# Streaming encoder step on one core: the next memory head's key and value units placed around the scores, the first weight unit placed ahead of the norm, memory rows prepared inside the output projection

## The diff under test

It does five things. (1) In the memory stage the key unit and the value unit of the next head go to TP banks instead of ACC banks; TensorE runs the first after the sums of squares of the present head's queries and the second after its scores. The turn of the sample's probabilities goes from a TP bank to an ACC bank, and the splits of the weights move with the units. (2) `first_unit` at the start of both mixers and of the dense part runs the first weight unit row tile by row tile as the tiles are prepared; the sums of squares stand between its two halves, the spreading of the root behind them, in TP banks. (3) At the memory stage the first head's key and value units stand around the sums of squares in the same way. (4) The memory rows are squared, normalised and turned inside the output projection: TensorE turns them ahead of its last unit. (5) The small chain on `lru_lambda` runs ahead of the token tiles (layer 0) and within the dense part (layer 1), and the state rows are turned after the first third of the dense part; several loops are unrolled for it.

```diff
@@ -471,14 +471,40 @@
             def norm_sums():
                 t.skip("sq_sum", C - 1)
                 pe.wait_ge(s["sq_sum"], t.next("sq_sum").n)
+                square_sums()
+
+            def square_sums():
                 bank = open_tp()
                 for tt in range(TT):
                     mm = nc.tensor.matmul(bank[0:rows(tt), tt:tt + 1], SQ[:, tt * P:tt * P + rows(tt)], ones[:, 0:1],
                                           start=True, stop=True)
                 mm.then_inc(s["tp_ready"], 1)
 
-            def norm_statistics():
-                norm_sums()
+            def first_unit():
+
+                done = [t.next("sq_sum").n for c in range(C)]
+                wh, wl = (unit3(w) for w in weights())
+                for m in range(2):
+                    bank = open_acc()
+                    for c in range(C):
+                        if m == 0:
+                            pe.wait_ge(s["sq_sum"], done[c])
+                        for h in range(2):
+                            cols = slice(h * HALF, (h + 1) * HALF)
+                            mm = product(bank[:, h, 0:HALF], (wh[:, c, m * P:(m + 1) * P], wl[:, c, m * P:(m + 1) * P]),
+                                         (XH[:, c, cols], XL[:, c, cols]), c == 0, c == C - 1)
+                    mm.then_inc(s["acc_ready"], 1)
+                    if m == 0:
+                        square_sums()
+                pe.wait_ge(s["diag"], t.next("diag").n)
+                for tiles in (range(4), (4,)):
+                    bank = open_tp()
+                    for tt in tiles:
+                        n, at0 = rows(tt), (tt % 4) * P
+                        mm = nc.tensor.matmul(bank[:, at0:at0 + n], ones[0:n, :], SQT[0:n, tt * P:tt * P + n], start=True, stop=True)
+                    mm.then_inc(s["tp_ready"], 1)
+
+            def norm_broadcast():
...
@@ -727,11 +755,8 @@
                 for n in range((layer + 1) * len(A_AT) - 2, (layer + 1) * len(A_AT)):
                     pe.wait_ge(free_a(n), n // 2 + 1)
                 features((YH, YL), C, lambda c: pe.wait_ge(s["mixed"], PAIRS * layer + c + 1))
-                for u in range(3):
+                for u in range(2):
                     features((YH, YL))
-                norm_statistics()
-
-
                 pe.wait_ge(s["mem_normed"], t.next("mem_normed").n)
                 for pair in range(4):
                     bank = open_tp()
@@ -740,21 +765,29 @@
                             mm = nc.tensor.transpose(bank[:, (c * 2 + mt) * P:(c * 2 + mt + 1) * P],
                                                      MEM[:, mt, (pair * 2 + c) * P:(pair * 2 + c + 1) * P], ident[:, :])
                     mm.then_inc(s["tp_ready"], 1)
+                features((YH, YL))
                 pe.wait_ge(s["tp_free"], t.last("tp", 4))
+                def memory_unit():
+                    wh, wl = (unit3(w) for w in weights())
+                    bank = open_tp()
+                    for mt in range(2):
+                        cols = slice(mt * P, (mt + 1) * P)
...
+                        for c in range(C):
+                            mm = product(bank[:, mt * UW:(mt + 1) * UW], (MTH[:, c, cols], MTL[:, c, cols]),
+                                         (wh[:, c, :], wl[:, c, :]), c == 0, c == C - 1)
+                    mm.then_inc(s["tp_ready"], 1)
+
+                memory_unit()
+                norm_sums()
+                memory_unit()
+                norm_broadcast()
                 for i in t.loop(2, **PER["mem", "pe"]):
                     for head in range(2):
-                        for kv in range(2):
-                            wh, wl = (unit3(w) for w in weights())
-                            bank = open_acc()
-                            for mt in range(2):
-                                cols = slice(mt * P, (mt + 1) * P)
-                                for c in range(C):
-                                    mm = product(bank[:, mt, 0:UW], (MTH[:, c, cols], MTL[:, c, cols]),
-                                                 (wh[:, c, :], wl[:, c, :]), c == 0, c == C - 1)
-                            mm.then_inc(s["acc_ready"], 1)
+                        more = 2 * i + head + 1 < MEM_HEADS
                         features((XH, XL))
                         pe.wait_ge(s["mk"], t.next("mk").n)
                         pe.wait_ge(s["mc_in"], t.next("mc_in").at(0, 32))
+                        pe.wait_ge(s["tp_free"], t.last("tp", 4))
                         for src in (MF, MC[:, :, 0, :]):
                             bank = open_tp()
                             for dc in range(2):
...
@@ -770,6 +803,8 @@
                                 mm = nc.tensor.matmul(bank[0:rows(tt), tt:tt + 1], (SQ, SQT)[dc][:, tt * P:tt * P + rows(tt)],
                                                       ones[:, 0:1], start=dc == 0, stop=dc == 1)
                         mm.then_inc(s["tp_ready"], 1)
+                        if more:
+                            memory_unit()
                         pe.wait_ge(s["mq_lo"], t.next("mq_lo").n)
                         bank = open_acc()
                         for tt in range(4):
@@ -791,11 +828,12 @@
                                 mm = nc.tensor.transpose(bank[:, tt * P:(tt + 1) * P], PM[:, tt, mt * P:(mt + 1) * P], ident[:, :])
                             mm.then_inc(s["tp_ready"], 1)
                         pe.wait_ge(s["pms"], t.next("pms").n)
-                        bank = open_tp()
+                        bank = open_acc()
                         for mt, turn in enumerate((nc.tensor.matmul, nc.tensor.transpose)):
-                            mm = turn(bank[:, mt * NEW:(mt + 1) * NEW], SQT[0:NEW, mt * P:(mt + 1) * P], ident[0:NEW, 0:NEW])
-                        mm.then_inc(s["tp_ready"], 1)
-                        pe.wait_ge(s["tp_free"], t.last("tp", 4))
+                            mm = turn(bank[:, 0, mt * NEW:(mt + 1) * NEW], SQT[0:NEW, mt * P:(mt + 1) * P], ident[0:NEW, 0:NEW])
+                        mm.then_inc(s["acc_ready"], 1)
+                        pe.wait_ge(s["tp_free"], t.last("tp", 2 if more else 4))
+                        pe.wait_ge(s["acc_free"], t.last("acc", 2))
                         for dc in range(2):
                             bank = open_acc()
                             for which, (b, cols, n) in enumerate(((0, slice(0, SEQ), SEQ), (1, slice(SEQ, T), NEW))):
...
-
-                def ffn_piece(tiles):
+
+                def ffn_piece(tiles, first=False):
                     for pair in range(tiles // 2):
-                        features((XH, XL))
+                        if first and pair == 0:
+                            first_unit()
+                        else:
+                            features((XH, XL))
                         features((XH, XL))
                     pairs = [t.next("hidden").n for pair in range(tiles // 2)]
                     features((YH, YL), tiles, lambda c: pe.wait_ge(s["hidden"], pairs[c // 2]))
@@ -821,14 +860,14 @@
                         features((YH, YL), tiles)
 
                 if layer == 0:
-                    for i in t.loop(2, **PER["dense", "pe"]):
-                        ffn_piece(8)
-                    ffn_piece(6)
+                    ffn_piece(8, True)
                     pe.wait_ge(s["outc"], layer + 1)
                     bank = open_acc()
                     for c in range(C):
                         mm = nc.tensor.transpose(bank[0:8, c // 4, (c % 4) * P:(c % 4 + 1) * P], OUTC[:, c, :], ident[:, :])
                     mm.then_inc(s["acc_ready"], 1)
+                    ffn_piece(8)
+                    ffn_piece(6)
                 else:
 
                     pe.wait_ge(s["earlier"], 1)
...
             def output_projection(row, to=XH):
-                for i in t.loop(2, **PER["out", "act"]):
-                    for u in range(2):
-                        for f, m in enumerate(unit_tiles()):
-                            prepare(m, i * 4 + (2 * u + f), row, to)
-                t.skip("tp", 1)
-                if to is XH:
-                    t.skip("acc", 1)
+                for u in range(4):
+                    for f, m in enumerate(unit_tiles()):
+                        prepare(m, 2 * u + f, row, to)
+                    if row % ROWS == R_NMEM and u == 1:
+                        memory_squares(row // ROWS)
+                    if row % ROWS == R_NMEM and u == 2:
+                        memory_turned(row - R_NMEM)
+                if row % ROWS != R_NMEM:
+                    t.skip("tp", 3 if to is XH else 1)
+
+            def memory_squares(layer):
+                act.wait_ge(s["mem_in"], 32 * (layer + 1))
...
+                split_high()
+                act.wait_ge(s["tp_ready"], t.next("tp").n)
+                split_high()
+                t.skip("tp", 2)
+                t.skip("acc", 1)
                 for i in t.loop(2, **PER["mem", "act"]):
                     for head in range(2):
```

(125 more changed lines are left out.)

95 lines of the change are left out of this document (27 added, 68 removed).

## What the kernel has to compute

```python
def rms_norm(x, g):
    y = x * lax.rsqrt(jnp.mean(x * x, axis=-1, keepdims=True) + EPS)
    return y * g

def memory_kv(mem, g_in, w_k, w_v, g_k):          # prompt's memory; the sample's keys and values come from a cache
    m = rms_norm(mem, g_in)
    k = rms_norm((m @ w_k).reshape(B, M, MEM_HEADS, MEM_HEAD_DIM), g_k)
    v = (m @ w_v).reshape(B, M, MEM_HEADS, MEM_HEAD_DIM)
    return k, v

def memory_attention(h, mem_k, mem_v, w_q, g_q, w_o):
    q = rms_norm((h @ w_q).reshape(B, L, MEM_HEADS, MEM_HEAD_DIM), g_q)
    s = jnp.einsum('blhd,bmhd->bhlm', q, mem_k) * (MEM_HEAD_DIM ** -0.5)
    p = jax.nn.softmax(s, axis=-1)
    o = jnp.einsum('bhlm,bmhd->blhd', p, mem_v).reshape(B, L, D_MODEL)
    return o @ w_o

def layer(l, x, ...):
    h = rms_norm(x, norm_mix[l])
    ...                                            # h @ w_in, RG-LRU, latent attention -> mixed
    x = x + mixed @ w_out[l]
    x = x + memory_attention(rms_norm(x, norm_mem[l]), mem_k, mem_v, w_mq[l], mq_head_norm[l], w_mo[l])
    hf = rms_norm(x, norm_ffn[l])
    x = x + (swiglu(hf, ...) if l % 2 == 0 else moe_swiglu(hf, ...))
```

## Where the time went without the edit

| | before |
|---|---|
| time, median of 3 (range) | 3135.9 us (3129.58 to 3138.05) |
| the profiled execution: time / span | 3138.45 us / 3136.7 us |
| TensorE matmul busy | 2792.0 us (89%) |
| VectorE busy | 1973.3 us (63%) |
| ScalarE busy | 1378.6 us (44%) |
| chain that ended last, by engine | TensorE 70%, VectorE 17%, ScalarE 8% |
| granted TensorE clock, mean | 0.932 |

### Its profile

How to read it: one execution, slowest core, us unless ns; L and a number is a source line. 1 busy time by engine, 2 the same in 40 slices (tenths; PEclk the granted TensorE clock), 3 DMA queues, 4 the chain that set the end, 5 groups by cost and what they waited for, 6 DMA issues and landing times.

```text
span 3136.7 us, 43483 instructions
## 1 busy us (share of the span) xinstructions
PE 2792.0 (89%) x17912; PEld 2556.5 (82%) x17912; DVE 1973.3 (63%) x3318; ACT 1378.6 (44%) x1938; POOL 315.5 (10%) x457
## 2 busy tenths in 40 slices
PE   2999699988888999999899789999788889999996
PEld 1999677778878999999899777788688868888884
DVE  4667567765544443435676667765554579889987
ACT  1344256652332221213334246654333357777772
POOL 4000133310000000000000033330000100000001
PEclk9999899988978999999899889998798889999998
DMA  4422200002312222222222200002232389999995
GB/s 128 139 81 71 50 18 18 1 27 83 108 55 73 67 86 85 81 81 81 62 68 81 58 18 18 10 7 91 71 103 68 118 306 384 385 391 388 388 380 184
DMA packets 219142, 385.25 MB, mean 123 GB/s; under 512 B 34486, under 2 KB 156406, under 8 KB 218944
## 3 DMA queue, kind: packets, MB, share of 16 engines
q1 hardware_dynamic: 202640, 329.80, 30.0%
q0 software_dynamic: 16304, 52.66, 4.8%
HBM read 352.99 MB, written 29.44 MB: 122 GB/s over the span
## 4 chain that ended last, share of the span: by engine, by line
PE 70%; DVE 17%; ACT 8%; issue 2%; DMA 1%; POOL 1%; DVEq 0%; ACTq 0%; POOLq 0%
PE ACC L437 19%; PE ACC L439 19%; PE ACC L438 19%; PE TP L437 3%; PE TP L438 3%; PE TP L439 3%; ACT P L1156 2%; DVE XC L1558 1%; DVE WL L1380 1%; DVE PTL L1408 1%; ACT SQT L1156 1%; PE TP L921 1%; ACT PM L1258 1%; ACT WH L974 1%; PE TP L791 1%
## 5 line engine op out<-in xcount | busy, mean ns | idle before, releaser
L437 PE MATMUL ACC<-XH,WH 128*128 128x288 f32 x1984 | 589.0, 297 | 3.5 <-DVE WL L1380 3.5
L439 PE MATMUL ACC<-XH,WL 128*128 128x288 f32 x1984 | 591.7, 298 | 0.0
L438 PE MATMUL ACC<-XL,WH 128*128 128x288 f32 x1984 | 590.2, 297 | 0.0
L2074 DVE TENSOR_TENSOR WL<-MW,WH 128x2048 fp32r<-128x2048 f32 x192 | 436.9, 2289 | 75.7 <-ACT WH L1314 75.7
L974 ACT ACTIVATE WH<-RAW 128x2048 fp32r<-128x2048 f32 (+1 forms) x129 | 238.1, 1846 | 456.1 <-PE ACC L439 451.2
L1314 ACT ACTIVATE WH<-MW 128x2048 fp32r<-128x2048 f32 x192 | 367.9, 1917 | 144.6 <-PE ACC L439 93.1
L1380 DVE TENSOR_TENSOR WL<-RAW,WH 128x2048 fp32r<-128x2048 f32 (+1 forms) x129 | 284.0, 2202 | 152.7 <-ACT WH L974 152.5
L437 PEld LDWEIGHTS ACC<-XH,WH 128*128 128x128 f32 x1984 | 375.0, 189 | 5.7 <-DVE WL L1380 5.4
L438 PEld LDWEIGHTS ACC<-XL,WH 128*128 128x128 f32 x1984 | 375.2, 189 | 0.0
L439 PEld LDWEIGHTS ACC<-XH,WL 128*128 128x128 f32 x1984 | 373.9, 188 | 0.0
L437 PE MATMUL ACC<-YH,WH 128*128 128x288 f32 x864 | 257.9, 298 | 5.6 <-DVE YL L1408 3.9
(11 more groups left out here) (487 smaller groups left out, 6204.5 us busy)
## 6 DMA issues: line engine op xcount, KB each, us to landing
MW<-in_moe_w_dram SPq DMA_DIRECT2D x192, 1024.0 KB, 8.1
RAW<-in_w_in_dram SPq DMA_DIRECT2D x36, 1024.0 KB
RAW<-in_ffn_w_dram SPq DMA_DIRECT2D x30, 1024.0 KB
dispatched<-ZT POOLq DMA_DIRECT2D x4, 2048.0 KB, 17.8
RAW<-in_w_out_dram SPq DMA_DIRECT2D x8, 1024.0 KB
RAW<-in_w_mk_dram SPq DMA_DIRECT2D x8, 1024.0 KB
RAW<-in_w_mv_dram SPq DMA_DIRECT2D x8, 1024.0 KB
RAW<-in_w_mq_dram SPq DMA_DIRECT2D x8, 1024.0 KB
```

The source lines that it names most:

```text
L437: nc.tensor.matmul(out, a[0], b[0], start=first, stop=False)
L438: nc.tensor.matmul(out, a[0], b[1], start=False, stop=False)
L439: return nc.tensor.matmul(out, a[1], b[0], start=False, stop=last)
L2074: v.tensor_tensor(low, MW[raw_place(PLACE[key])][:].rearrange("p j n -> p (j n)"), high.bitcast(F32), ALU.subtract)\
```

## A guess before measuring

The prediction took TensorE, its standstills and its clock behind them, as the bound. Idle time removed, less weight splits, plus clock: 90 - 10 + 30 = 110 us, so 3026 us, between 2985 and 3070.

## On the chip

Run time went down by 3.6%.

| | before | after |
|---|---|---|
| time, median of 4 (range) | 3136.98 us (3129.58 to 3149.82) | 3024.86 us (3018.93 to 3033.35) |
| ratio, 95% interval | | 0.964 [0.9601, 0.968] |
| the profiled execution: time / span | 3138.45 us / 3136.7 us | 3033.35 us / 3031.6 us |
| matmul busy (17912 matmuls in both) | 2792.0 us | 2768.0 us |
| TensorE idle (span less busy) | 344.7 us | 263.6 us |

The same matmuls run. The span is 105.1 us shorter: 81.1 us of it is idle time of TensorE, 24.0 us is busy time.

The account below looks back on a forecast made before the run.

Parts of the forecast that it names:

- TensorE is the bound, and no work goes away: Whole kernel: TensorE's standstills and the clock behind them set the time; the change only moves work into its waits.
- The softmax wait, 28 of 37.2 us to go: Memory heads: six of eight have a next head whose unit covers the 4.7 us wait, so about 28 us goes.
- The covering unit: Memory heads: a key or value unit of 48 matmuls lasts about 5 us at full clock, some 10 at half.
- The waits at the norms and for the memory rows, 47 and 9 us to go: Five norm entries and the memory rows: about 47 us and all 9 us of TensorE's waiting should go.
- 10 us given back for weight splits: Directly ahead of each query unit: weight splits on VectorE take back 10 us of the gain.
- The clock, 30 us to come back, mostly from the memory stages: Memory stages of both layers: 30 us counted as coming back through a higher granted clock.
- gap of 45 us: Memory stages of both layers: about 45 us, from granted clock 0.85 in the memory heads against 0.98 in the dense part.
- The strongest way to the other side: Each head and layer: keys, values or loads miss one query unit by 15 us; 120 us return, ending near 3146 us.
- small waits in the 90 us: Small waits counted beside the softmax, norm and memory-row waits, within about 90 us of TensorE idle time removed.

Follow-up runs that it names:

- run 16: Not a run label but a count: the unchanged kernel before was run 16 times beside the one with the filled wait; 3129.86 to 3147.75 us.
- the one with the filled wait: Kernel before plus 16 extra matmuls in each memory head between scores and softmax wait; ratio 0.9975, 3131.17 us.

## Review

### Why the prediction was right, and where one of its terms was misplaced

The change made the kernel 3.6% faster (3136.98 to 3024.86 us), where 3026 us was forecast, 110 us less than before. The main cause is that TensorE, which bounds the kernel, no longer stands still while short chains on VectorE and ScalarE run. Its idle time fell by 81.1 us, from 344.7 to 263.6 us, with the same 17912 matmuls. In the two traces that is 81.1 of 105.1 us; the other 24.0 us are busy time at a higher granted clock. Putting three of the new orders back together (value unit ahead of the scores, norm ahead of the first unit, memory rows behind the output projection) cost 2.98% of the time, 94 us with some 15 us to either side, and in the trace brought back 62.9 us of the idle time and 23.6 us of busy time.

- **TensorE is the bound, and no work goes away: right.** Matmul counts are equal; VectorE and ScalarE do the same work to within 8 us.
- **The softmax wait, 28 of 37.2 us to go: right.** TensorE waited 4.7 us for the softmax in each of eight heads; six of them were to be covered by a weight unit of the next head. It fell to 9.2 us, the last head of each layer. With only the value unit moved back ahead of the scores it was 37.1 us again, and the kernel was 45 us slower, with some 15 us to either side. The covering unit, forecast at about 5 us at full clock, lasts 5.9 us.
- **The waits at the norms and for the memory rows, 47 and 9 us to go: they went in full (51.9 and 9.1 us), but the cause was given too simply.** I put all of it down to the work placed in the waits. With the norm put back ahead of the first unit at the start of both mixers and of the dense part, those stretches still were 13.9 us shorter than before; the order gave 18.6 us of 32.5 us there. The rest is other work that had held TensorE too. At the start VectorE ran the small chain on `lru_lambda` between the sums of squares and the root; with it moved, TensorE's wait for the root fell from 12.2 to 4.6 us. At the end of the dense part the same chain and the turned state rows were moved, and which of them gave how much stays open. At the two memory entries, which are 37.1 us shorter, putting the memory rows back behind the output projection brought a wait of 8.2 us in each layer and made the entries 25.2 us longer; the other 11.9 us go with the first head's two units around the sums of squares, which no run took away alone.
- **10 us given back for weight splits: near in size, wrong in place, and read from no row.** I expected VectorE's splits to hold TensorE ahead of each query unit. The wait for a split grew by 11.6 us (3.5 to 15.1 us), but at the second weight unit of the three entries (start of both mixers, start of the dense part), 3.9 to 4.0 us each: there VectorE splits it only behind the root row and the first scaled result. With the split moved earlier 1.8 to 1.9 us were left each time, and they end on that same scaled result. At the query units no such wait came. What did come in the heads is 3.8 us more of waiting for the sample's probabilities (7.6 to 11.4 us).
- **The clock, 30 us to come back, mostly from the memory stages: size near (24.0 us of busy time), the picture of the memory heads wrong.** The forecast took 30 us out of a gap of 45 us that came from the heads' row alone. The two stretches ahead of the first head, from the end of the output projection on, went from a granted clock of 0.81 to 1.00 and gave 10.1 us. In the heads it only went from 0.83 to 0.85 and from 0.87 to 0.90: 9.9 us in both layers, which is less than the same heads differ from trace to trace (below). I had read the low clock there as the consequence of the softmax wait. Filling that wait in the kernel before with 16 extra matmuls in each head raised the clock only to 0.87 and 0.92, and the heads got no shorter (346.2 us against 345.6 us). TensorE had been at work there, and the clock fell a few matmuls behind the turns of the probabilities instead, with waits of 1.04, 0.67 and 1.01 us around them, and a second time in a head behind a stretch of turns and one-column sums in which TensorE had waited 0.8 and 0.4 us. The Trainium skill (TensorE: Matmul & The Clock Gate, Part 4: PE-mode transpose) says that a transposition does not count as work for the clock gate in the way a matmul does. That fits both places, though no run here kept the turns apart from the short waits or from the sums, so which of them it is stays open.
- **The strongest way to the other side, 15 us in each head if keys, values or cache loads were not ready within one query unit: it did not come.** They were ready: the changed kernel's trace has no wait of TensorE for them.

What the total owes to luck: the forecast of 3026 us lies 1 us from a median whose four executions spread over 14 us. Without what was given back, about 96 us of idle time went where 90 us were counted, and about 15 us came back where 10 us were; the two misses cancel. The 6 us of small waits in the 90 us and the 10 us given back were read from no row. And at the same order and the same idle time (15.2 to 16.1 us), the memory heads of a layer took from 149.7 to 163.2 us in different kernels, with the granted clock between 0.91 and 0.82.

### What to carry to other kernels

Where the bounding engine waits for a short chain again and again, look for a whole unit of its own work that needs nothing of that chain, and that a free bank can hold: 48 matmuls of 5.9 us covered a wait of 4.7 us. Work that is needed later but depends on nothing late (memory rows here, small parameter chains) belongs in an earlier stretch where the other engines have room; here such moves were worth 13.9 us at the norms without any reordering of units. After such a move look at what the helper engine now does last before the next unit, since that is where the wait comes back. And price the clock from a stretch only together with what the engine did in it: part of the half clock is not tied to the wait that one removes.

### What the hardware showed unexpectedly

- TensorE's granted clock fell to half (1.2 GHz of 2.4) without a long wait before. In the changed kernel it did so at 870.4 us, in the sums behind the key turns, after 13.7 us at full clock with a single wait of 0.8 us; the key unit behind it then took 8.6 us, where the value unit, also 48 matmuls, had taken 5.9 us at full clock.

```profile
867.44 0.60 PE L795 MATMUL TP<-ident,MC 128*128 128x128 f32 x4
868.83 0.35 PE L803 MATMUL TP<-ones,SQ 128*128 128x1 f32 x2 [0.79 <-ACT SQT L1299]
...
870.38 0.56 PE L803 MATMUL TP<-ones,SQT 128*128 128x1 f32 x2
...
871.39 0.58 PE L437 MATMUL TP<-WH,MTH 128*128 128x256 f32 x1
```

- Where in the heads it falls differs between kernels that have the same instructions there: 9.4 us between two traces in layer 0 (clock 0.85 and 0.91), 13.5 us in layer 1 (0.90 and 0.82). One kernel varies as well: the kernel before, run 16 times beside the one with the filled wait, had a mean granted clock from 0.928 to 0.935 and took 3129.86 to 3147.75 us. The Trainium skill (TensorE: Matmul & The Clock Gate, Part 1) says that the same kernel has a different number of slow matmuls at its start from run to run; the rows of the heads show one in the middle, between kernels. A difference of this size in one trace says nothing about an edit.
